# Hymba-style layer on one core: a per-head norm on token columns, and side work of the attention stage laid out over all its units

## Chip, cores and metric

One Trainium2 chip, one of its cores. The metric is the device time of one execution in microseconds (us). The kernel before was timed in three runs: 2853.06, 2857.15 and 2857.38 us, median 2857.15 us.

## What is computed

One decoder layer over 512 prompt tokens and 8 sample tokens (one new token each, with 2048 past tokens in pages of a key/value cache), width 2048. RMSNorm; one input projection split into differential attention (8 heads of 128, two softmax maps of 64 each per head) and a Mamba-2 mixer (16 heads, convolution of width 4 over 12 tiles of 128 channels, then SiLU); both outputs joined, an output projection, a squared-ReLU MLP, a gated per-layer embedding and a final norm. The parts that matter here:

```python
w = p[:, :, 0] - lam * p[:, :, 1]                    # two softmax maps
o = einsum('bhqk,bkhd->bqhd', w, v)
o = rmsnorm(o, w_sub, 1e-5) * (1.0 - lam_init)       # per head, over its 128 features
xbc = silu(b + sum(xpad[:, j:j + t] * w[j] for j in range(4)))
dt = softplus(dt_raw + dt_bias)
g = y * silu(z)
```

## The kernel before, in words

All five engines run one program each, in an order written out by hand, and meet through semaphores. The work falls into stages. Up to about 600 us the input projection runs, with the key pages of the sample tokens beside it on GpSimd. From 604 us on the attention stage runs, then the chunked scan of the Mamba mixer (to about 935 us), then output projection, MLP, embedding and gate, in which TensorE is fed by weight slabs.

The attention stage is a loop over s, written out on TensorE, VectorE and ScalarE alike. Unit s is head s // 4 and block s % 4 of 128 queries; there are UN = 32. The units are pipelined over iterations. In iteration s TensorE issues, in this order: the two score products of unit s (`scores`, L1331), the page product s + 4 (`page_values`, L1278: one lot of four sample value pages times its placed softmax weights, into banks 6 and 7), the turned weights of unit s - 2 (`turn`, L1340), and at s % 4 == 3 the value product of the head that is complete (`values`, L1349, into bank 5). VectorE: `biased(s)` (adds the distance penalty and takes the maximum, L1810; at the first block of a head it makes that head's penalty row, L1804), `inverse(s-1)` (L1818), `weights(s-2)` (L1824), `place(s+5)` (L1831, puts page weights into the stationary operand), and then side work. ScalarE: `a_exp(s)` (L676), `a_second(s-1)`, `a_wcopy(s-3)` (L692), and its share of the side work. Exp, sigmoid, square root and logarithm live in different function tables, and a change between them is an ACT_TABLE_LOAD in the rows; copies, squares and scaled copies need none.

A page lot goes into one of three buffers. The DMA queue (SyncE, L473) loads lot u when page product u - 3 is done. Behind lot 27 it loads z back from memory into the room of the third buffer (L507, 2 MB; it waits for page product 25), and lots 28 to 31 have two buffers. It then waits for 7 normed heads (L514) and loads the first sample states.

Side work in the loop before the change:

- Head norm. ScalarE copies head h out of bank 5 at s = 4h + 8 (`a_out`, L698) and squares it into hq (L742). TensorE sums over the 128 features with a product by ones, at s = 4h + 9 (`head_sum`, L1358), so that the sum stands in all 128 partitions, 512 columns wide. ScalarE takes the root at s = 4h + 10 (`head_root`, L728, Sqrt), VectorE the reciprocal of 128x512 (L1868) and the product with the output and the gain (L1871) at s = 4h + 11 (`head_norm`). TensorE's next `values` waits for the root. Heads 0 to 6 go this way in the loop; head 7 and the sample tokens are normed behind it.
- Convolution. Tile j: first tap on ScalarE (`a_tap`, L707) at s = j + 3, three taps on VectorE (`taps`, L1847) at s = j + 4, sigmoid on ScalarE in pairs at even s from 6 to 16 (`a_sigmoid`, L720), product on VectorE in pairs at odd s (`silu`, L1860).
- dt. Six pieces on VectorE (`dt_step`, L1876 to L1909) at s = 6, 8, 10, 12, 13 and 15, on 16 partitions of 520 columns; piece 3 has a reciprocal (L1892). ScalarE adds an exponential at 7, a logarithm at 9 and an exponential at 15.
- z. Eight tiles: sigmoids in pairs at s = 24, 26, 28, 30 (L724), products in pairs at s = 25 to 31 (L1863).

From s = 33 on VectorE makes the x rows (`x_rows`, L1913) out of the convolved tiles, into the room in which the sigmoids' buffer eb lies.

The few lines on which the order hangs, from TensorE's loop and VectorE's:

```python
def values(h):
    pe.wait_ge(a_wt, 4 * (h + 1))
    if h >= 1:
        pe.wait_ge(n_rt, h)
...
link(dve.reciprocal(q_, q_))
stt_(o_, o_, gcol[:, G_SUB:G_SUB + 1], q_, ALU.mult, ALU.mult).then_inc(n_o, 1)
...
if j == 0 and used is not None:
    sp.wait_ge(s_vu, at(used, 3, i))
```

## Time and profile before

| | us |
|---|---|
| median of three runs | 2857.15 |
| the profiled execution's own time | 2856.58 |
| span of its profile | 2854.8 |
| TensorE busy (share of the span) | 2687.3 (94%) |
| VectorE busy | 1332.4 (47%) |
| ScalarE busy | 777.8 (27%) |
| GpSimd busy | 585.9 (21%) |
| DMA, value pages | 128 issues of 512.0 KB, 5.9 us from issue to landing |

The profile is of one execution. Times in a row are microseconds from the span's start unless marked ns. In a row of instructions in order of time the first figure is the start, the second the busy time of the merged group, x the number of records, and a bracket gives the idle time before it and what ended that. A plain fp32 product leaves two records, a transpose one. The granted clock (PEclk) is given as a share of the full one, so 1.0 is 2.4 GHz and 0.5 is 1.2 GHz. A DMA share of 1.0 is all 16 engines busy.

### The profile page before, as it was taken

To read this page: it belongs to the slowest core of one execution; us is meant where nothing else is said; L and a number is where in the kernel's file an instruction comes from. 1 tells how busy PE (TensorE), PEld (TensorE's weight loads), DVE (VectorE), ACT (ScalarE), POOL (GpSimd) and SP (SyncE) were. 2 spreads that over 40 slices of the span, in tenths; PEclk is the share of its full clock that TensorE was granted. 3 is DMA by queue.
4 is the path that set the end of the run, shared out by engine and by line. 5 is a ranking of instruction groups with operands and counts; after the bars stand their busy time and mean duration, and the time that the engine had idled before them with its cause. 6 is when DMAs were issued, how large, how long until landed. Compare 5 with 4: busy or idle time off the path is not lost.

```text
span 2854.8 us, 50050 instructions
## 1 busy us (share of the span) xinstructions
PE 2687.3 (94%) x21661; PEld 2563.3 (90%) x21661; DVE 1332.4 (47%) x1501; ACT 777.8 (27%) x967; POOL 585.9 (21%) x290
## 2 busy tenths in 40 slices
PE   7999999966767999999999999999999999999998
PEld 7999999922245999999999999999999999999998
DVE  4277777629668323433333333343343333336433
ACT  3111111137643213222222222222222222223222
POOL 0098999200036010100000000001000000002322
PEclk9999999989867999999999999999999999999999
DMA  4388898398713222333333333323333233322233
GB/s 131 111 282 269 281 300 287 121 372 347 287 52 109 92 81 77 102 97 97 104 97 97 96 97 104 97 91 110 97 103 98 90 103 97 102 91 88 90 96 113
DMA packets 294895, 396.42 MB, mean 139 GB/s; under 512 B 14773, under 2 KB 256051, under 8 KB 292982
## 3 DMA queue, kind: packets, MB, share of 16 engines
q1 hardware_dynamic: 271688, 380.23, 40.8%
q10 hardware_dynamic: 22990, 13.01, 1.5%
q8 instruction: 170, 2.79, 0.4%
q14 instruction: 47, 0.39, 0.0%
HBM read 377.71 MB, written 15.58 MB: 138 GB/s over the span
## 4 chain that ended last, share of the span: by engine, by line
PE 80%; DVE 7%; POOL 5%; DMA 4%; issue 2%; ACT 1%; SPq 1%; ACTq 0%; DVEq 0%; POOLq 0%
PE ps L1178 25%; PE ps L1180 25%; PE ps L1183 25%; POOL kpage L1027 3%; DMA kpage<-in_cache_k 1%; DMA vpage<-in_cache_v 1%; DVE wl L1653 1%; PE ps L1278 1%; POOL dl L1072 1%; DVE hq L1868 1%; PE ps L1541 1%; DVE yb L1847 1%; DVE se L1810 1%; POOL bx L1080 1%; DMA xs<-in_x_sample 0%
## 5 line engine op out<-in xcount | busy, mean ns | idle before, releaser
L1178 PE MATMUL ps<-uh,wh 128*128 128x260 f32 x4512 | 1184.8, 284 | 19.3 <-DVE wl L1653 13.8
L1180 PE MATMUL ps<-ul,wh 128*128 128x260 f32 x4512 | 1180.7, 283 | 0.0
L1653 DVE TENSOR_TENSOR wl<-raw,wh 128x1024 fp32r<-128x1024 f32 (+1 forms) x418 | 579.8, 1387 | 1248.0 <-ACT wh L607 1247.9
L607 ACT ACTIVATE wh<-raw 128x1024 fp32r<-128x1024 f32 (+1 forms) x418 | 440.7, 1055 | 1803.8 <-PE ps L1183 1758.2
L1183 PE MATMUL ps<-uh,wl 128*128 128x260 f32 x4512 | 907.9, 283 | 0.0
L1178 PEld LDWEIGHTS ps<-uh,wh 128*128 128x128 f32 x4512 | 853.4, 189 | 21.8 <-DVE wl L1653 10.1
L1180 PEld LDWEIGHTS ps<-ul,wh 128*128 128x128 f32 x4512 | 851.5, 189 | 0.0
L1183 PEld LDWEIGHTS ps<-uh,wl 128*128 128x128 f32 x4512 | 696.6, 189 | 0.0
L1178 PE MATMUL ps<-hh,wh 128*128 128x260 f32 x2048 | 536.6, 283 | 0.0
L1180 PE MATMUL ps<-hl,wh 128*128 128x260 f32 x2048 | 534.5, 282 | 0.0
L1183 PE MATMUL ps<-hh,wl 128*128 128x260 f32 x2048 | 410.6, 282 | 0.0
L1027 POOL TENSOR_TENSOR kpage<-kpage,qbc 128x1024 f32<-128x1024 f32 x128 | 356.4, 2817 | 157.8 <-DMA kpage<-in_cache_k 157.5
L1178 PEld LDWEIGHTS ps<-hh,wh 128*128 128x128 f32 x2048 | 385.7, 188 | 2.5 <-DVE pj L2134 2.5
L1180 PEld LDWEIGHTS ps<-hl,wh 128*128 128x128 f32 x2048 | 385.3, 188 | 0.0
L1183 PEld LDWEIGHTS ps<-hh,wl 128*128 128x128 f32 x2048 | 314.6, 188 | 0.0
L1101 POOL TENSOR_TENSOR stm<-stm,ecol 128x1024 f32<-128x1024 f32 x8 | 16.2, 2029 | 1272.1 <-DMA stm<-in_state_ssm 1092.4
L1720 DVE TENSOR_REDUCE sc<-kpage 128x16 f32<-128x1024 f32 x128 | 154.5, 1213 | 75.4 <-POOL kpage L1027 75.4
L2134 DVE TENSOR_TENSOR pj<-pj,ps 128x1040 f32<-128x1040 f32 x128 | 157.5, 1230 | 0.0
L1087 POOL TENSOR_TENSOR acc<-acc,sq 128x520 f32<-128x520 f32 x20 | 27.0, 1351 | 443.9 <-ACT sq L856 190.4
L1278 PE MATMUL ps<-vpage,zpad 128*32 128x512 f32 x512 | 71.1, 677 | 39.5 <-DMA vpage<-in_cache_v 37.0
L1278 PEld LDWEIGHTS ps<-vpage,zpad 128*32 128x32 f32 x512 | 15.7, 117 | 77.1 <-issue 68.5
L1340 PEld LDWEIGHTS ps<-ident,se 128*128 128x128 f32 x80 | 10.7, 168 | 68.7 <-DVE se L1824 61.2
(333 smaller groups left out, 1532.1 us busy)
## 6 DMA issues: line engine op xcount, KB each, us to landing
kpage<-in_cache_k SPq DMA_DIRECT2D x128, 512.0 KB, 4.8
vpage<-in_cache_v SPq DMA_DIRECT2D x128, 512.0 KB, 5.9
raw<-in_w_up SPq DMA_DIRECT2D x128, 512.0 KB, 3.7
raw<-in_w_down SPq DMA_DIRECT2D x128, 512.0 KB, 3.4
raw<-in_w_in SPq DMA_DIRECT2D x88, 512.0 KB, 4.6
raw<-in_w_out SPq DMA_DIRECT2D x32, 512.0 KB, 3.5
raw<-in_w_ple_gate SPq DMA_DIRECT2D x32, 512.0 KB, 3.4
xt<-in_x_prompt SPq DMA_DIRECT2D x8, 1024.0 KB, 9.1
```

Source lines behind the costliest of these rows:

```text
L607: A(wh[:, c % 2, 0:elems], raw[:, c % 2, 0:elems], ACT.Copy).then_inc(hi_ready, 1)
L1027: pool.tensor_tensor(kpage[:, s], kpage[:, s], qbc[:, b], ALU.mult).then_inc(s_km, 1)
L1072: pool.tensor_tensor(dl[h % 4], dl[h % 4], cbt[:, g], ALU.mult).then_inc(f_m, 1)
L1080: pool.tensor_tensor(bx, stt[:, t % 2], bcc[:, t // 4], ALU.mult).then_inc(g_c, 1)
L1178: mm(ps[:, bank + 2 * m + f, 0:HALF], h_, xh[:, f * HALF:(f + 1) * HALF], start=st, stop=False)
L1180: mm(ps[:, bank + 2 * m + f, 0:HALF], h_, xl[:, f * HALF:(f + 1) * HALF], start=False, stop=False)
L1183: z = mm(ps[:, bank + 2 * m + f, 0:HALF], l_, xh[:, f * HALF:(f + 1) * HALF], start=False, stop=en)
L1278: last = mm(ps[32 * j:32 * j + 32, 6 + f, :], zpad[:, n % 2, j, w0:w0 + 32], vpage[V_SET[n]][:, j, f * 512:(f + 1) * 512], start=False, st ...
L1541: mm(ps[:, b + f, a0 - f * HALF:a1 - f * HALF], x_, ident[:, a0 - lo_c:a1 - lo_c], start=False, stop=False)
L1653: tt(wl[:, c % 2, 0:elems], raw[:, c % 2, 0:elems], wh[:, c % 2, 0:elems].bitcast(F32), ALU.subtract).then_inc(lo_ready, 1)
L1720: dve.tensor_reduce(sc[:, pg // PAGES, pg % PAGES, :], kpage[:, pg % 4].rearrange("p (c n) -> p c n", n=DK), AX, ALU.add)\
L2134: tt(x_, x_, group_view(g + j), ALU.add).then_inc(group_free, 1)
```

## The change

The head norm of heads 0 to 6 is computed on token columns. TensorE multiplies each block of 128 tokens of hq by one column of ones, which leaves the sums as 128 tokens x 4 columns (`token_sums_of_head`, at s = 4h + 9). ScalarE takes the root of these 4 columns into a new buffer hrc (s = 4h + 10), VectorE their reciprocal in the same iteration, and TensorE spreads the inverse back over all partitions with four products of the broadcast column and the identity (`inverse_spread`, at s = 4h + 11, between the scores and the page product). VectorE multiplies output, gain and spread inverse straight out of bank 5 in that iteration, ahead of `place` and the taps. The semaphore of the normed heads counts two a head. The next head's `values` waits for this last product instead of the root. Head 7 and the sample tokens stay as they were.

The side work gets other places: convolution tile j at s = 2j + 3 (first tap) and 2j + 4 (taps), sigmoids in pairs at s = 8, 12, ... 28, products in pairs at s = 9, 13, ... 29; dt pieces at s = 5, 9, 13, 17, 21, 25, with ScalarE's logarithm at 11 and last exponential at 22; z's sigmoids four at a time at s = 30 and 32, their products at s = 31 and 32. The buffer oacc (sample output) moves to the room of the high weight halves, since the taps now use its old room for longer.

```diff
--- before.py
+++ after.py
@@ -147,6 +147,7 @@
         ptab = const("ptab", [NB * PAGES], I32)
         rsum = const("rsum", [3, 2])
         halfs = const("halfs", [2])
+        hrc = const("hrc", [QB])
 
         xt = sb("xt", [QB, D_MODEL], F32, "PJ")
         xs = sb("xs", [D_MODEL], F32, "PJ", 32768)
@@ -238,7 +239,7 @@
         fst = sb("fst", [8, NS], F32, "UH", 49152)
         zpad = sb("zpad", [2, 4, 40], F32, "XX", 16384)
         wnew = sb("wnew", [P], F32, "XX", 17664)
-        oacc = sb("oacc", [AW], F32, "WL", 4096)
+        oacc = sb("oacc", [AW], F32, "WH", 4096)
         yb = sb("yb", [4, SEQ], F32, "WL")
         eb = sb("eb", [4, T], F32, "UH", 32768)
         hq = sb("hq", [SEQ], F32, "XX", 18176)
@@ -510,7 +511,7 @@
 
             src = d["state_ssm"][0].rearrange("b h p n -> (h p) b n")
             sp.wait_ge(a_t, UN)
-            sp.wait_ge(n_o, NH - 1)
+            sp.wait_ge(n_o, 2 * NH - 2)
             for t in range(2):
                 sp.dma_start(stt[:, t], src[t * P:(t + 1) * P]).then_inc(g_in[t], 16)
             sp.wait_ge(s_vu, 4 * NB)
@@ -723,8 +724,8 @@
                         act.wait_ge(z_in, 16)
                     A(eb[:, j % 4], pj[:, TZ + j - CT, :], ACT.Sigmoid).then_inc(c_e, 1)
 
-            def head_root(h, q_=hq, bank=5, n=SEQ):
-                act.wait_ge(n_s, h + 1)
+            def head_root(h, q_, bank, n=SEQ):
+                act.wait_ge(n_s, h + NH)
                 A(q_[:, 0:n], ps[:, bank, 0:n], ACT.Sqrt, bias=epsc[:, 1:2], scale=1.0 / P).then_inc(n_rt, 1)
 
             for s in range(UN + 7):
@@ -738,16 +739,17 @@
                     h = s // QB - 2
                     a_out(h)
                     if h:
-                        act.wait_ge(n_o, h)
+                        act.wait_ge(n_o, 2 * h)
                     A(hq if h < NH - 1 else hq7, ps[:, 5, :], ACT.Square).then_inc(n_q, 1)
                 if 8 <= s < UN + 4 and s % QB == 2:
-                    head_root(s // QB - 2)
+                    act.wait_ge(n_s, 2 * (s // QB) - 3)
+                    A(hrc, ps[:, 5, 0:QB], ACT.Sqrt, bias=epsc[:, 1:2], scale=1.0 / P).then_inc(n_rt, 1)
 
                 if s == 7:
                     act.wait_ge(d_v, 1)
                     A(sp5[1][0:NSH], sp5[1][0:NSH], ACT.Exp, scale=-1.0).then_inc(d_s, 1)
                     A(hcol[0:NSH, 2:3], hcol[0:NSH, 1:2], ACT.Exp).then_inc(d_s, 1)
-                if s == 9:
+                if s == 11:
                     act.wait_ge(d_v, 2)
                     A(sp5[3][0:NSH], sp5[2][0:NSH], ACT.Ln).then_inc(d_s, 1)
                 if s == 31:
@@ -762,17 +764,17 @@
                         act.wait_ge(e_t, g + 4)
                         A(btok[:, :, g, :], ps[:, 6 + g, :].rearrange("p (c n) -> p c n", c=QB), ACT.Copy)\
                             .then_inc(e_bc, 1)
-                if s == 15:
+                if s == 22:
                     act.wait_ge(d_v, 3)
                     A(ecat[0:NSH, 0:NB], sp5[4][0:NSH, SEQ:T], ACT.Exp).then_inc(d_s, 1)
-                if 3 <= s < CT + 3:
-                    a_tap(s - 3)
-                if s % 2 == 0 and 6 <= s < CT + 6:
-                    a_sigmoid(s - 6)
-                    a_sigmoid(s - 5)
-                if s % 2 == 0 and 24 <= s < 32:
-                    a_sigmoid(CT + s - 24)
-                    a_sigmoid(CT + s - 23)
+                if s % 2 and 3 <= s < 2 * CT + 3:
+                    a_tap(s // 2 - 1)
+                if s % QB == 0 and 8 <= s < 2 * CT + 8:
+                    a_sigmoid(s // 2 - 4)
+                    a_sigmoid(s // 2 - 3)
+                if s in (30, 32):
+                    for j in range(4):
+                        a_sigmoid(CT + 2 * (s - 30) + j)
                 if s == 4:
                     act.wait_ge(c_dv, 1)
                     A(csr, pj[:, TX:TX + CT, SEQ:T], ACT.Sigmoid).then_inc(c_de, 1)
@@ -828,7 +830,7 @@
                     dec_square(0)
 
             act.wait_ge(f_y, NSH)
-            act.wait_ge(n_o, NH + 1)
+            act.wait_ge(n_o, 2 * NH)
             for t in range(NH):
                 A(uh[:, t], pj[:, TQ + t, :], ACT.Copy).then_inc(z_h, 1)
                 if t == 0:
@@ -1344,7 +1346,7 @@
             def values(h):
                 pe.wait_ge(a_wt, 4 * (h + 1))
                 if h >= 1:
-                    pe.wait_ge(n_rt, h)
+                    pe.wait_ge(n_o, 2 * h)
                 for k in range(QB):
                     last = mm(ps[:, 5, k * P:SEQ], vtok[:, k, h * P:(h + 1) * P],
                               wt[:, h % 2, k, k * P:SEQ], start=(k == 0), stop=(k == QB - 1))
@@ -1352,14 +1354,31 @@
 
             pe.wait_ge(s_vso, 3)
 
-            def head_sum(h, q_=hq, bank=5, n=SEQ):
+            def head_sum(h, q_, bank, n=SEQ):
 
                 pe.wait_ge(n_q, h + 1)
                 mm(ps[:, bank, 0:n], ones, q_[:, 0:n], start=True, stop=True).then_inc(n_s, 1)
+
+            def token_sums_of_head(h):
+
+                pe.wait_ge(n_q, h + 1)
+                for q in range(QB):
+                    last = mm(ps[:, 5, q:q + 1], hq[:, q * P:(q + 1) * P], ones[:, 0:1], start=True, stop=True)
+                last.then_inc(n_s, 1)
+
+            def inverse_spread(h):
+
+                pe.wait_ge(n_o, 2 * h + 1)
+                for q in range(QB):
+                    last = mm(ps[:, 5, q * P:(q + 1) * P], hrc[:, q:q + 1].to_broadcast([P, P]), ident,
+                              start=True, stop=True)
+                last.then_inc(n_s, 1)
 
             for s in range(UN + 5):
                 if s < UN:
                     scores(s)
+                if 11 <= s < UN + 4 and s % QB == 3:
+                    inverse_spread(s // QB - 2)
                 if s < UN - 4:
                     page_values(s + 4)
                 if 2 <= s < UN + 2:
@@ -1408,7 +1427,7 @@
                         last.then_inc(e_t, 1)
                 if s >= 9 and s % QB == 1:
                     pe.wait_ge(a_oc, s // QB - 1)
-                    head_sum(s // QB - 2)
+                    token_sums_of_head(s // QB - 2)
 
             for g in range(2):
                 for c in range(QB):
@@ -1936,6 +1955,11 @@
                     inverse(s - 1)
                 if 2 <= s < UN + 2:
                     weights(s - 2)
+                if 8 <= s < UN + 4 and s % QB == 3:
+                    h = s // QB - 2
+                    o_ = pj[:, TQ + h, 0:SEQ]
+                    dve.wait_ge(n_s, 2 * h + 2)
+                    stt_(o_, o_, gcol[:, G_SUB:G_SUB + 1], ps[:, 5, :], ALU.mult, ALU.mult).then_inc(n_o, 1)
                 if s + 5 < 4 * NB:
                     place(s + 5)
                 if s == 3:
@@ -1950,16 +1974,16 @@
                 if s == 5:
                     dve.wait_ge(c_de, 1)
                     link(tt(xnew, xnew, csr, ALU.mult))
-                if 4 <= s < CT + 4:
-                    taps(s - 4)
-                if s % 2 and 7 <= s < CT + 7:
-                    silu(s - 7)
-                    silu(s - 6)
-                if s % 2 and 25 <= s < 33:
-                    silu(CT + s - 25)
-                    silu(CT + s - 24)
-                if s in (6, 8, 10, 12, 13, 15):
-                    dt_step((6, 8, 10, 12, 13, 15).index(s))
+                if s % 2 == 0 and 4 <= s < 2 * CT + 4:
+                    taps(s // 2 - 2)
+                if s % QB == 1 and 9 <= s < 2 * CT + 9:
+                    silu((s - 9) // 2)
+                    silu((s - 7) // 2)
+                if s in (31, 32):
+                    for j in range(4):
+                        silu(CT + 4 * (s - 31) + j)
+                if s in (5, 9, 13, 17, 21, 25):
+                    dt_step(s // 4 - 1)
                 if s == 28:
                     dve.wait_ge(s_vu, 4 * NB)
                     dve.tensor_copy(oacc.rearrange("p (f n) -> p f n", f=2), ps[:, 6:8, :])\
@@ -1971,12 +1995,14 @@
                                     ps[:, 7, 0:64].rearrange("p (h b) -> p h b", h=NH)).then_inc(s_dor, 1)
                 if s == 31:
                     columns()
+                if s == 33:
+                    dve.wait_ge(c_m, JOBS)
                 if 33 <= s < 37:
                     for t in (2 * (s - 33), 2 * (s - 33) + 1):
                         x_rows(t)
-                if 8 <= s < UN + 4 and s % QB == 3:
-                    h = s // QB - 2
-                    head_norm(h, pj[:, TQ + h, 0:SEQ], hq)
+                if 8 <= s < UN + 4 and s % QB == 2:
+                    dve.wait_ge(n_rt, s // QB - 1)
+                    dve.reciprocal(hrc, hrc).then_inc(n_o, 1)
             for g in range(2):
                 dve.wait_ge(e_cb, g + 1)
                 dve.tensor_copy(cbt[:, g], ps[:, 3 + g, :].rearrange("p (c n) -> p c n", c=QB)).then_inc(e_cbc, 1)
@@ -2004,7 +2030,7 @@
             for s in range(10):
                 if s in (1, 2):
                     if s == 2:
-                        dve.wait_ge(n_o, NH + 1)
+                        dve.wait_ge(n_o, 2 * NH)
                     lo(SL_OUT + s - 1)
                 for h in (2 * s, 2 * s + 1):
                     if h < NSH:
```

## Rows read from the trace of the kernel before

**Rows 1.** Busy time by stretch, engine by engine; last PEclk, DMA share, GB/s

```profile
640.00:675.00 35.00, 23.91 (x152) 8.84 (x149) 32.89 (x89) 31.71 (x62) 0.00 (x0) 0.97 1.03 416
675.00:730.00 55.00, 36.90 (x202) 13.69 (x201) 47.79 (x115) 38.52 (x77) 0.00 (x0) 0.83 0.75 273
730.00:775.00 45.00, 31.86 (x190) 11.84 (x192) 24.77 (x80) 29.73 (x66) 0.00 (x0) 0.92 0.95 370
775.00:845.00 70.00, 49.36 (x233) 31.34 (x225) 48.06 (x92) 33.74 (x64) 14.40 (x14) 0.74 0.16 46
1000.00:1100.00 100.00, 100.00 (x826) 99.01 (x826) 24.50 (x20) 20.18 (x19) 10.43 (x8) 1.00 0.26 80
```

**Rows 2.** Waits of the DMA queue, 600 to 800: us in total, times, longest

```profile
SPq L473 <- PE ps L1278: 33.1, 9, 7.8
```

**Rows 3.** TensorE in order of time: page products 8, 15, 25 and 31

```profile
632.78 3.64 PE L1278 MATMUL ps<-vpage,zpad 128*32 128x512 f32 x16 [2.91 <-DMA vpage<-in_cache_v]
...
668.08 1.92 PE L1278 MATMUL ps<-vpage,zpad 128*32 128x512 f32 x16 [0.81 <-DMA vpage<-in_cache_v]
...
736.66 1.92 PE L1278 MATMUL ps<-vpage,zpad 128*32 128x512 f32 x16
...
774.52 1.92 PE L1278 MATMUL ps<-vpage,zpad 128*32 128x512 f32 x16 [1.84 <-DMA vpage<-in_cache_v]
```

**Rows 4.** The DMA queue in order of time: z's load

```profile
740.60 0.39 SPq L507 DMA_DIRECT2D pj<-z_scr  x1
```

**Rows 5.** Groups by line and shape, 600 to 830: busy us, mean ns | idle before

```profile
L1868 DVE RECIPROCAL hq<-hq 128x512 f32<-128x512 f32 x7 | 23.4, 3343 | 0.0
...
L707 ACT ACTIVATE yb<-pj,gcol,cwcol 128x512 f32<-128x512 f32 x12 | 9.6, 803 | 2.1 <-DVE pj L1860 2.1
...
L1847 DVE SCALAR_TENSOR_TENSOR yb<-pj,cwcol,yb 128x511 f32<-128x511 f32 x12 | 9.0, 747 | 1.0 <-ACT yb L707 1.0
...
L1818 DVE RECIPROCAL rsum<-sums 128x2 f32<-128x2 f32 x32 | 5.1, 158 | 0.0
...
L724 ACT ACTIVATE eb<-pj 128x520 f32<-128x520 f32 x8 | 4.6, 628 | 0.0
...
L1892 DVE RECIPROCAL sp<-sp 16x520 f32<-16x520 f32 x1 | 3.4, 3384 | 0.0
```

**Rows 6.** ScalarE in order of time: units 8, 9 and 10

```profile
655.26 0.40 ACT L676 ACTIVATE se<-se,nmx 128x128 f32<-128x128 f32 x1 [0.78 <-DVE nmx L1814]
...
662.46 0.51 ACT L676 ACTIVATE se<-se,nmx 128x256 f32<-128x256 f32 x1
...
664.23 1.28 ACT L752 ACT_TABLE_LOAD   x1
...
668.18 0.62 ACT L676 ACTIVATE se<-se,nmx 128x384 f32<-128x384 f32 x1
...
670.39 1.28 ACT L728 ACT_TABLE_LOAD   x1
671.68 0.69 ACT L728 ACTIVATE hq<-ps,epsc 128x512 f32<-128x512 f32 x1
```

**Rows 7.** TensorE in order of time: turned weights, scores, eight small products

```profile
729.29 0.44 PE L1340 MATMUL ps<-ident,se 128*128 128x128 f32 x2 [0.56 <-DVE se L1824]
...
731.82 0.49 PE L1331 MATMUL ps<-pj 64*128 64x128 f32 x4
...
824.96 1.95 PE L1415 MATMUL ps<-pj 128*128 128x128 f32 x16
```

**Rows 8.** VectorE in order of time: scores 8 and 28, weights 31, x rows

```profile
654.50 0.29 DVE L1810 CUSTOM_DVE_ANT_0 se<-ps,alibi 128x128 f32<-128x128 f32 x1
...
780.89 0.29 DVE L1810 CUSTOM_DVE_ANT_0 se<-ps,alibi 128x128 f32<-128x128 f32 x1
...
812.34 0.75 DVE L1824 SCALAR_TENSOR_TENSOR se<-se,rsum 128x512 f32<-128x512 f32 x1 [0.26 <-ACT se L682]
...
823.12 1.28 DVE L1913 TENSOR_TENSOR xd<-ps,dtk 128x512 f32<-128x512 f32 x2
```

## The prediction, made before the changed kernel ran

> **What bounds the kernel now.** I read the share of busy time by slices first, then the busy times of chosen stretches, then who waits for whom, and last the instructions in order of time on each engine. Behind 1000 us TensorE is busy for the whole of each stretch [rows 1], and nothing of the change lies there. The change lies in the attention stage, 604 to 845 us, where TensorE is busy for some 70% of the time [rows 1]: its 32 units run in step with 32 lots of sample value pages, each 4 x 512 KB = 2.10 MB. Two things take turns at the head. From 640 to 675 us the transfers move 416 GB/s at a DMA share of 1.03, so they are the limit: page product 8 starts at 632.78 and product 15 at 668.08 [rows 3], 35.30 / 7 = 5.04 us a lot, and 2.10 MB in 5.04 us is again 416 GB/s. From 675 to 730 us they move only 273 GB/s, and from 730 to 775 us 370 [rows 1]. The DMA queue then waits for TensorE, 33.1 us in nine waits [rows 2]: the page product that frees a buffer is late, because the weights before it in TensorE's order are late on VectorE. VectorE is busy 47.8 of 55 us there and 32.9 of 35 us before [rows 1]. Transfer time lost: 55 x (1 - 273/416) = 18.9 us and 45 x (1 - 370/416) = 5.0 us. So no more than 23.9 us can be had before product 31; behind it (775 to 845 us, DMA share 0.16) latencies count.
>
> **Part 1, the compact head norm (heads 0 to 6).** Removed from VectorE: 7 reciprocals of 128x512, 3.34 us each, 23.4 us [rows 5]. Added: 7 reciprocals of 4 columns at 0.16 us (that of 2 columns [rows 5]; they can't be free, and the first bound above is the 3.34 us of the long one). TensorE gets four products of one column in place of one of 512, and the spreading of the inverse, four products 128x128; eight such take 1.95 us [rows 7], so 0.98 us a head. ScalarE's root of 4 columns costs between nothing and the 0.69 us of the 512-column one [rows 6]; I take 0.69, the side against the change. The table loads around it stay.
>
> New waits: the spreading stands ahead of the page product in every fourth unit, and waits for a reciprocal that waits for a root, which comes behind a table load. Is the ring that this makes slower than the transfers? One turn is four units: reciprocal 0.16, spreading 0.98, page product 1.92 [rows 3], turned weights, head values and the first scores of the next unit 731.82 - 729.29 + 0.25 (half of the scores' 0.49) = 2.78 [rows 7], biased scores to exponential 655.26 - 654.50 = 0.76 [rows 6, 8], ScalarE's unit with output copy, square, two sigmoids and two table loads 662.46 - 655.26 = 7.20 less the 0.80 of a first tap that moves to odd units [rows 5, 6] = 6.40, the next unit 664.23 - 662.46 + 0.80 = 2.57, then exponential to the root's end 671.68 + 0.69 - 668.18 = 4.19 [rows 6]. Sum 19.76 us, against 4 x 5.04 = 20.16 us for the pages. It fits, by 0.4 us. The new wait of the next head's values for the norm's last product costs nothing: that product follows the weights for which TensorE waits anyway; without this cover it is under 0.8 us.
>
> On ScalarE's table loads rows and page differ. The load at 670.39 takes 1.28 us and the root behind it starts at 671.68, 0.01 us later [rows 6]. The Trainium skill's page "ScalarE: Activation LUTs", section "What ACT_TABLE_LOAD costs", has a drain of about 1.38 us beside the 1.28 us; by it the ring, with three loads in it, would be about 4.1 us longer and bind at 23.9 us. The rows show no such drain, and the sum goes by them; rival 4 says what a dearer load would do.
>
> **Part 2, the dealing.** Taps cost 3 x 0.75 us of VectorE a tile [rows 5]. In units 4 to 15, twelve tiles become six, four of the six dt pieces' unit numbers rise, and two long reciprocals go: 13.4 + 6.7 us and about 9 us of dt work leave a stretch of some 60 us in which VectorE was full. They come back in units 16 to 26, where the tiles add 13.4 us, but 23.4 us of reciprocals have gone in all. The worst clump is dt piece 3, now in unit 17: its reciprocal of 3.38 us [rows 5] with two products of about a tap's 0.75 us, some 3.5 us beyond the slack of its slot; piece 5 in unit 25 some 1.5 us. Each is shorter than one lot, and three buffers hide it. If they did not, 5.0 us.
>
> **Pages after the change.** Product 15 is now behind the first spreading: exponential 8 at 655.26 + 6.40 + 2.57 + 4.19 + 0.16 + 0.98 = 669.6 us, 1.5 us later than now, which the buffers take. By the ring, product 31 starts at 669.6 + 4 x 19.76 + 5.0 = 753.6 us. By the transfers: product 25 at 668.08 + 10 x 5.04 = 718.5 us. Now z's load leaves 740.60 - 736.66 = 3.94 us after that product's start [rows 3, 4] and product 31 starts 774.52 - 740.60 = 33.92 us after the load, a stretch set by z's 2.1 MB and by two buffers instead of three. That gives 718.5 + 3.9 + 33.9 = 756.4 us. The transfers bind: 774.5 - 756.4 = **18.1 us earlier**. Bounds: 23.9 us if they never idle; 13.1 us if the 5.0 us of clumps is lost.
>
> **The tail.** Four terms. (a) Biased scores 28 start 780.89 - 774.52 = 6.37 us after product 31 [rows 3, 8]; without the reciprocal TensorE sets it, 1.92 + 2.78 = 4.70: -1.7. (b) Unit 31 loses 3.34 and gains two z products at a tap's 0.75 [rows 5]: -1.8. (c) Unit 32 now has the last four z tiles in front of weights 31: about three 512-column passes of ScalarE at 0.63, a load of 1.28, four sigmoids at 0.63 [rows 5, 6], the last product 0.75 = 6.4, less 1.2 of VectorE's own work there: +5.2. (d) From weights 31 at 812.34 to the last x rows at 823.12 [rows 8] 3.34 go, while reciprocal, spreading and head values (some 2.1) enter the chain: between -1.2 and 0, I take -0.6. Together +1.1, bounds -3 (if c overlaps) and +5. The oacc buffer moved to another place costs nothing: that region is idle until the first output weights; the state loads wait for the same head as now.
>
> **Sum.** -18.1 + 1.1 = -17.0 us. The profiled execution took 2856.58 us (span 2854.8), so 2839.6 us; it lies 0.57 us below the median of the runs shown (2857.15), so **2840 us**. A measurement of this kernel can tell about 0.2%, 5.7 us, from no change.
>
> **Rivals.** (1) *TensorE's clock binds the ring.* A page product takes 3.64 us at 632.78 and 1.92 us at 668.08 [rows 3]: 1.2 GHz against 2.4 GHz after waits. At the low level the 0.98, 1.92 and 2.78 us of the ring nearly double, +5.3 us a turn, 25.1 us. For: the granted clock was 0.83 from 675 to 730 us. Against: 0.97 from 640 to 675 us, when pages set the pace [rows 1]. Low in half the turns: product 31 at 753.6 + 10.6 = 764.2 us, gain 10.3 - 1.1, **2848 us**.
> (2) *The pages can't come faster.* Between products 15 and 31, 16 lots and z's load came in 106.4 us, 335 GB/s; if that were the memory's rate, nothing is gained and the tail adds 1: **2858 us**. Against: 416 GB/s for 35 us on end [rows 1] and nine waits of the queue for TensorE [rows 2]. The Trainium skill's page "DMA: Bandwidth & Descriptors", section "Specifications", has a limit of about 358 GB/s of HBM for one core; by it 17 lots take 99.6 us and the result would be about 2851 us. The 416 GB/s is above it.
> (3) *Slower: the spreading blocks the pages.* At unit 11 TensorE reached its page product at 668.08 while the root ended at 672.37 [rows 3, 6]. If the queue stood 4.3 + 0.16 + 0.98 = 5.4 us at each of the five heads before product 31 and no buffer hid it, 27 us are added to the transfers' 756.4: 783.6 us, **2867 us**. It decides from 18.1 / 5 = 3.6 us a head. Against: in the ring's sum three page products of a turn of four don't stand behind the spreading, and two lots stand ready.
> (4) *A table load is dearer than its row*, because it empties ScalarE first, some 1.4 us each: product 31 at 669.6 + 4 x (19.76 + 4.1) + 5.0 = 770.0 us, gain 4.5 - 1.1, **2854 us**. This is what the Trainium skill's page "ScalarE: Activation LUTs" would give. Against: the 0.01 us of [rows 6].
>
> **How the numbers follow.** Forecast 0.74 (2832 to 2845), rival 1 0.13, rival 2 0.07 (a third of it at the faster end), rival 3 0.05, rival 4 0.01. Low end: 23.9 us and a tail of -1: 2832. High end: 13.1 us with a tail of +5 is 2849, and rival 1 with the mean tail 2848; a little more of a tail gives 2851. Outside lie rivals 2 to 4 and the edges, 0.18. Faster by over 0.2%: 0.74 + 0.13 + 0.03 (of rival 2 and the edges) = 0.90; within: 0.05; slower: 0.05.
>
> **What would show it.** Pages: a rate near 416 GB/s from 675 to about 740 us, product 31 near 756 us, the DMA queue's waits for TensorE well below 33 us. Norm: seven reciprocals of 4 columns near 0.16 us, spreading near 0.98 us a head. Tail: a stretch of 5 us between inverse 31 and weights 31 with ScalarE in four sigmoids; the distance from product 31 to the first y work about 1 us longer than now. Wrong: the page product waits for the spreading in most heads, the rate stays below 350 GB/s, or VectorE still is the one that TensorE waits for in units 16 to 26.

## The result, and the profile of the changed kernel

The changed kernel takes 2849.05 us (median of 20 executions, 2844.46 to 2855.59), the kernel before 2857.08 (20 executions, 2852.36 to 2860.65) beside it: ratio 0.9974, 95% interval 0.9967 to 0.998. It is faster by 8.0 us by the medians and 7.4 by the ratio, where 17 were forecast.

The profiled execution took 2854.89 us (span 2853.1), 5.8 us above its median, so its total can't be set against that of the one before. Its stage can. In all profiles of this study the start of the stage differs by up to 6 us (the first page product starts between 577.8 and 583.9 us) with the same code ahead of it, and the time from the rows of b (L1425) to the end is the same within 3 us (2028.6 to 2031.5). So two distances are compared throughout:

- the **front**, from page product 3 to page product 31: before 599.97 to 774.52, 174.6 us; after 602.97 to 768.74, 165.8 us; forecast 756.4 - 599.97 = 156.4 us;
- the **tail**, from page product 31 to the rows of b: before 774.52 [rows 3] to 823.87, 49.4 us; after 768.74 to 822.96, 54.2 us; forecast 1.1 us more than before, 50.5.

Busy time by stretch of the changed kernel, columns as in [rows 1]:

```profile
640.00:675.00 35.00, 26.25 (x175) 10.25 (x175) 23.12 (x76) 23.57 (x54) 0.00 (x0) 0.95 1.02 414
675.00:730.00 55.00, 44.30 (x277) 19.83 (x277) 39.56 (x116) 40.92 (x86) 0.00 (x0) 0.88 0.93 357
730.00:775.00 45.00, 33.03 (x205) 14.22 (x197) 30.50 (x101) 31.01 (x66) 0.00 (x0) 0.89 0.76 294
775.00:845.00 70.00, 51.59 (x231) 36.23 (x231) 38.49 (x85) 34.96 (x64) 14.44 (x14) 0.69 0.15 46
```

The middle stretch went from 273 GB/s [rows 1] to 357, not to 416, and VectorE from 47.8 of 55 us to 39.6. Who the DMA queue waits for, 600 to 800 us, as in [rows 2]:

```profile
SPq L474 <- PE ps L1280: 24.3, 9, 5.6
```

The wait for TensorE went from 33.1 to 24.3 us: 8.8 us less, which is what the front gained. TensorE in order of time around the page products 15, 19, 23 and 31:

```profile
672.27 1.16 PE L1373 MATMUL ps<-ident,hrc 128*128 128x128 f32 x8 [2.05 <-DVE hrc L2005]
673.36 1.92 PE L1280 MATMUL ps<-vpage,zpad 128*32 128x512 f32 x16
...
693.44 2.07 PE L1373 MATMUL ps<-ident,hrc 128*128 128x128 f32 x8 [2.04 <-DVE hrc L2005]
695.44 3.43 PE L1280 MATMUL ps<-vpage,zpad 128*32 128x512 f32 x16
...
715.67 0.48 PE L1342 MATMUL ps<-ident,se 128*128 128x128 f32 x1 [3.75 <-DVE se L1843]
716.08 2.08 PE L1333 MATMUL ps<-pj 64*128 64x512 f32 x4
719.10 2.07 PE L1373 MATMUL ps<-ident,hrc 128*128 128x128 f32 x8 [0.95 <-DVE hrc L2005]
721.11 2.54 PE L1280 MATMUL ps<-vpage,zpad 128*32 128x512 f32 x16
...
768.74 1.92 PE L1280 MATMUL ps<-vpage,zpad 128*32 128x512 f32 x16
```

L1373 is the spreading of the inverse, L1280 the page product. None of the four page products shown waits for a page: each follows the row ahead of it at once. Product 15 to 19 took 22.08 us and 19 to 23 took 25.67, where the ring was to take 19.76 and four lots take 20.16. Two things stand in these rows. TensorE waits 3.75 us for weights at 715.67, and its spreadings and page products run at two speeds: 1.16 and 1.92 us, or 2.07 and 3.43. VectorE, which is what the 3.75 us wait for:

```profile
708.93 3.38 DVE L1911 RECIPROCAL sp<-sp 16x520 f32<-16x520 f32 x1
...
713.79 0.56 DVE L1829 CUSTOM_DVE_ANT_0 se<-ps,alibi 128x384 f32<-128x384 f32 x1
```

That is dt piece 3, and behind it the next biased scores. The two new small operations by form, 600 to 830 us:

```profile
L746 ACT ACTIVATE hrc<-ps,epsc 128x4 f32<-128x4 f32 x7 | 1.8, 264 | 1.4 <-PE ps L1366 1.3
...
L2005 DVE RECIPROCAL hrc<-hrc 128x4 f32<-128x4 f32 x7 | 1.2, 178 | 9.1 <-ACT hrc L746 9.1
```

The tail, first VectorE, then ScalarE, then TensorE in order of time:

```profile
800.78 0.16 DVE L1837 RECIPROCAL rsum<-sums 128x2 f32<-128x2 f32 x1
...
805.32 2.53 DVE L1882 TENSOR_TENSOR pj<-pj,eb 128x520 f32<-128x520 f32 x4 [3.60 <-ACT eb L725]
807.77 0.75 DVE L1843 SCALAR_TENSOR_TENSOR se<-se,rsum 128x512 f32<-128x512 f32 x1
...
822.21 1.29 DVE L1932 TENSOR_TENSOR xd<-ps,dtk 128x512 f32<-128x512 f32 x2 [3.83 <-PE ps L1418]
```

```profile
803.36 1.28 ACT L725 ACT_TABLE_LOAD   x1
804.65 2.21 ACT L725 ACTIVATE eb<-pj 128x520 f32<-128x520 f32 x4
```

```profile
808.57 1.11 PE L1342 MATMUL ps<-ident,se 128*128 128x128 f32 x4 [5.37 <-DVE se L1843]
...
817.34 4.40 PE L1351 MATMUL ps<-wt,vtok 128*128 128x512 f32 x8 [0.93 <-DVE pj L1962]
```

From inverse 31 at 800.78 to weights 31 at 807.77 it is 6.99 us, with the four z products and their 3.60 us wait for ScalarE between them. Behind that TensorE has stood 5.37 us, and its value products take 4.40 us. The same eight in the kernel before took 2.40 us:

```profile
818.27 2.40 PE L1349 MATMUL ps<-wt,vtok 128*128 128x512 f32 x8
```

### The profile page after: what moved, and what is told of

It is laid out like the page before. It is cut to its first block, busy times and chain, and to the rows that moved or that the text cites. A ratio compares the mean times of both kernels' runs of the same rounds, so it can differ in the third digit from the quotient of the medians.

```text
span 2853.1 us, 50245 instructions
## 1 busy us (share of the span) xinstructions
PE 2700.4 (95%) x21759; PEld 2579.1 (90%) x21759; DVE 1316.9 (46%) x1501; ACT 772.4 (27%) x965; POOL 581.8 (20%) x290
## 3 DMA queue, kind: packets, MB, share of 16 engines
q1 hardware_dynamic: 271688, 380.23, 40.2%
## 4 chain that ended last, share of the span: by engine, by line
PE 80%; POOL 5%; DVE 5%; DMA 4%; issue 2%; SPq 2%; ACT 2%; ACTq 0%; DVEq 0%; POOLq 0%
PE ps L1180 26%; PE ps L1182 25%; PE ps L1185 25%; POOL kpage L1029 4%; DMA kpage<-in_cache_k 2%; DMA vpage<-in_cache_v 1%; PE ps L1280 1%; DVE wl L1672 1%; POOL dl L1074 1%; SPq L470 1%; PE ps L1560 1%; POOL bx L1082 1%; SPq L474 1%; DMA xs<-in_x_sample 0%; ACT wh L608 0%
## 5 line engine op out<-in xcount | busy, mean ns | idle before, releaser
L1672 DVE TENSOR_TENSOR wl<-raw,wh 128x1024 fp32r<-128x1024 f32 (+1 forms) x418 | 586.9, 1404 | 1248.1 <-ACT wh L608 1248.0
L1280 PE MATMUL ps<-vpage,zpad 128*32 128x512 f32 x512 | 76.0, 720 | 37.2 <-DMA vpage<-in_cache_v 37.1
L1280 PEld LDWEIGHTS ps<-vpage,zpad 128*32 128x32 f32 x512 | 16.3, 121 | 73.1 <-issue 70.6
L1829 DVE CUSTOM_DVE_ANT_0 se<-ps,alibi 128x128 f32<-128x128 f32 (+3 forms) x64 | 28.8, 488 | 72.1 <-PE ps L1333 72.1
```

Source lines behind the costliest of these rows:

```text
L1280: last = mm(ps[32 * j:32 * j + 32, 6 + f, :], zpad[:, n % 2, j, w0:w0 + 32], vpage[V_SET[n]][:, j, f * 512:(f + 1) * 512], start=False, st ...
L1672: tt(wl[:, c % 2, 0:elems], raw[:, c % 2, 0:elems], wh[:, c % 2, 0:elems].bitcast(F32), ALU.subtract).then_inc(lo_ready, 1)
L1829: dve.tensor_tensor_reduce(se[:, u % 3, c, 0:n], ps[:, (2 * u + c) % 3, 0:n], alibi[:, x0:x0 + n], 1.0, LOW, ALU.add, ALU.max, nmx[:, u % ...
```

## The experiments

Seventeen runs. The kernel before was timed again beside each group (2857.04 us for e1 to e4, 2857.94 for e5 to e8, 2859.37 for e9 to e11, 2860.59 for e12 and e13), so ratios are what compares groups; e14 to e17 are one execution each. Front and tail are of the one profiled execution of each run:

| kernel | front | tail | median us | ratio to before [95%] |
|---|---|---|---|---|
| before | 174.6 | 49.4 | 2857.08 | |
| changed | 165.8 | 54.2 | 2849.05 | 0.9974 [0.9967, 0.998] |
| e1 norm alone | 171.5 | 42.3 | 2848.83 | 0.9969 [0.9957, 0.9981] |
| e2 dealing alone | 160.5 | 56.6 | 2847.31 | 0.9966 [0.9957, 0.9976] |
| e3 page product first | 160.8 | 56.0 | 2848.25 | 0.9967 [0.9955, 0.9979] |
| e4 z products behind weights | 165.1 | 54.7 | 2848.64 | 0.9973 [0.9962, 0.9983] |
| e5 dealt to unit 23, z back | 161.1 | 42.5 | 2837.07 | 0.9934 [0.9921, 0.9948] |
| e6 e5, page product first | 161.1 | 46.3 | 2838.84 | 0.9936 [0.9922, 0.9949] |
| e7 e1 with the z block | 171.6 | 52.5 | 2857.29 | 0.9998 [0.9989, 1.0007] |
| e8 ten products in the tail | 164.8 | 52.5 | 2849.11 | 0.9971 [0.9958, 0.9983] |
| e9 five products in the tail | 165.4 | 48.9 | 2846.85 | 0.9952 [0.994, 0.9964] |
| e10 e5 with seven products | 160.1 | 40.2 | 2838.19 | 0.9925 [0.9912, 0.9939] |
| e11 dt reciprocal in four | 156.8 | 50.1 | 2846.87 | 0.9953 [0.994, 0.9966] |
| e12 e11 and e9 | 155.7 | 49.2 | 2843.92 | 0.9945 [0.9932, 0.9958] |
| e13 e5, dt reciprocal in two | 165.5 | 43.2 | 2838.03 | 0.992 [0.9907, 0.9934] |
| e14 e11 again | 158.0 | 52.4 | one, 2849.04 | |
| e15 e11 a third time | 156.5 | 54.4 | one, 2842.82 | |
| e16 changed again | 166.5 | 50.0 | one, 2847.56 | |
| e17 e13 again | 164.5 | 43.2 | one, 2840.38 | |

**The two parts alone.** e1 keeps the compact norm and puts the side work back to its old units; e2 keeps the new units and the old norm.

```diff
 e1:  -                if s % 2 == 0 and 4 <= s < 2 * CT + 4:
      -                    taps(s // 2 - 2)
      +                if 4 <= s < CT + 4:
      +                    taps(s - 4)
...
```

> Only the compact head norm, side work where it was before. Ring theory (one turn of root, reciprocal, spreading, page product, head values and next scores now sets the pace, and a turn that is late is not made up): VectorE keeps twelve tiles in units 4 to 15, the two long reciprocals there go, and each later turn has the spreading ahead of its page product; product 31 some 5 us earlier than in the kernel before, time 2853 us. Transfer theory (pages bind once VectorE is relieved): product 31 some 10 us earlier, 2847 us.

> Only the new places of the side work, with the 512-column reciprocal of 3.34 us kept in each head. Ring theory: TensorE's page products are not behind the norm, so the pages gain from the relief of units 4 to 15, but the reciprocals come on top of taps in the later units; the tail holds weights 31 as in the changed kernel. 2851 us. Transfer theory: the pages bind from unit 4 to about unit 20, 2845 us. If the dealing is the whole of the gain, 2849 us or less.

The norm alone gives 3.0 us in the front and 7.1 in the tail; the dealing alone gives 14.1 in the front (174.6 - 160.5) and takes 7.2 back in the tail. Neither expectation of e1 fits both its numbers: its front gained less than either theory had (5 and 10 us), its median is near the transfer theory's, by a tail that neither had. e2's 2847.31 us lies between its two theories (2845 and 2851) and fits its third sentence, that the dealing is the whole of the gain. Each part alone is worth about what both together are: with the dealing done, the norm makes the front 5.3 us longer (160.5 to 165.8), not shorter.

**The order in the ring.** e3 lets the page product go ahead of the spreading.

```diff
+                if s < UN - 4:
+                    page_values(s + 4)
                 if 11 <= s < UN + 4 and s % QB == 3:
                     inverse_spread(s // QB - 2)
-                if s < UN - 4:
-                    page_values(s + 4)
```

> The changed kernel with the page product ahead of the spreading in TensorE's order. Ring theory: 1.9 us (3.4 at the low clock) leave each turn that was 22.1 and 25.7 us, product 31 some 5 us earlier, 2844 us. Transfer theory: nothing to gain, 2849 us.

The front is 160.8, that of e2 without the new norm, so in these profiles those 5 us are the page product's wait behind the spreading. The total moved by 0.8 us by the medians and 2.0 by the ratios, within its uncertainty. A longer tail in this profile (56.0) takes 1.8 of the 5 us back; why the medians don't show the rest is open. In e3 too TensorE waits for the weights behind dt piece 3 (711.03, 3.75 us).

**The z block.** e7 is e1 with the z sigmoids at 30 and 32 and the products at 31 and 32. It also has the changed kernel's wait for all products of convolution and z ahead of the x rows (s = 33), which e1 leaves out; VectorE never stands for it: the first x rows follow weights 31 at once (812.22, 812.88).

```diff
+                if s in (31, 32):
+                    for j in range(4):
+                        silu(CT + 4 * (s - 31) + j)
-                if s % 2 and 25 <= s < 33:
-                    silu(CT + s - 25)
-                    silu(CT + s - 24)
```

> The kernel with the norm alone (2848.8 us) and only z's work moved to units 30 to 32. Theory that the z block in the tail costs 11.9 us, half by its wait and half by the low clock behind it: from product 31 to the turned b rows 54 us instead of 42.4, less some 2 us that z's pairs leave before product 31: 2858 us. Rival, as forecast: 5 us of wait and nothing behind it, 2852 us.

It costs 10.2 us in the tail (42.3 to 52.5), the front stays (171.5, 171.6), and the median goes from 2848.83 to 2857.29. VectorE in e7, in order of time:

```profile
805.24 0.16 DVE L1837 RECIPROCAL rsum<-sums 128x2 f32<-128x2 f32 x1
...
809.77 2.53 DVE L1882 TENSOR_TENSOR pj<-pj,eb 128x520 f32<-128x520 f32 x4 [3.60 <-ACT eb L725]
812.22 0.75 DVE L1843 SCALAR_TENSOR_TENSOR se<-se,rsum 128x512 f32<-128x512 f32 x1
```

The same 6.98 us as in the changed kernel, against 1.20 us in e1 (808.68 to 809.88). That is 5.8 of the 10.2 us. Another 3.2 lie behind weights 31: the last x rows start 12.44 us later (824.66), in e1 9.23 us (819.11). The last 1.2 lie ahead of inverse 31, which comes 32.4 us behind page product 31, in e1 31.1.

**An order that should have hidden it.** e4 moves the last four z products behind weights 31 and turns the last x rows ahead of the value products.

```diff
-                if s in (31, 32):
+                if s in (31, 33):
                     for j in range(4):
-                        silu(CT + 4 * (s - 31) + j)
+                        silu(CT + 2 * (s - 31) + j)
```

> The changed kernel with the last four z products behind weights 31 on VectorE and the last x rows turned ahead of the last head's values on TensorE. Theory that the tail costs 4.9 us more than before because weights 31 wait 5.8 us for the z products and the x rows wait 3.7 us behind head values at the low clock: the distance from product 31 to the turned b rows falls from 54.2 us to about 48 us, 2844 us. Rival, that what follows (GpSimd's rows, then the states) waits for the z products and the x rows in any case: 2848 us or more.

The theory fell. Weights 31 came 1.20 us behind inverse 31 (803.77, 804.97), but the x rows are written into the room of the sigmoids' buffer, so they now wait for the same z products (808.30), and TensorE stood 4.99 us one step later. The wait was moved, not removed: tail 54.7, median 2848.64 us.

**What the low clock costs.** e8 and e9 give TensorE ten and five products, which nobody reads, in its wait ahead of turn 31.

```diff
+                if s == UN + 1:
+                    pe.wait_ge(a_b, 2 * UN)
+                    for r in range(10):
+                        mm(ps[:, 1, :], ident, vtok[:, r % 4, 0:512], start=True, stop=True)
                 if 2 <= s < UN + 2:
                     turn(s - 2)
```

> The changed kernel with ten extra products of 128x512 whose result nobody reads, on TensorE where it waits for weights 31. Clock theory: they take the 5.4 us of the wait, the clock behind them is 2.4 GHz, and from weights 31 to the last x rows it takes some 9.5 us instead of 14.4: 2845 us. Rival, that VectorE and ScalarE set these 14.4 us: no change, 2849 us.

> The changed kernel with five extra 128x512 products on TensorE (their result is read by nobody) ahead of turn 31, where ten ran 8.75 us in e8 and ended about 3.2 us behind the weights of unit 31. Theory (what TensorE's low clock behind the 5.4 us wait costs is real time, and e8 lost it again by overrunning): five take about 4.4 us, end before the weights are ready, the last rows of x come about 8 us behind turn 31, product 31 to the rows of b takes about 49.4 us, the kernel 2844.5 us. Rival (the wait alone sets the tail; the clock falls again or nothing reaches the total): product 31 to the rows of b stays near 54, the kernel 2849 us.

In e8 they took longer than the wait; TensorE in order of time:

```profile
800.41 8.75 PE L1387 MATMUL ps<-vtok,ident 128*128 128x512 f32 x20
808.99 0.60 PE L1342 MATMUL ps<-ident,se 128*128 128x128 f32 x4
```

From turn 31 to the last x rows it is 817.03 - 808.99 = 8.04 us, against 822.21 - 808.57 = 13.64 in the changed kernel and 8.18 in e1: between these profiles the work behind the wait is 5.5 to 5.6 us dearer at the low clock. e8 lost most of it again by its own products, which ended some 3 us behind the weights, and its median is the changed kernel's. In e9 the five end before the weights are there; 8.27 us follow (806.93 to 815.20), and the tail is 48.9 us, as the theory had it (49.4). The ratio is 0.9952 against 0.9974, some 6 us by it, 2.2 by the medians; the two intervals lie just apart.

**The cause in the front.** e11 takes the 3.38 us reciprocal of dt piece 3 apart, four parts of 130 columns over units 15 to 21. The rest of piece 3 goes with it from unit 17 to 21, piece 4 from 21 to 23, and ScalarE's last exponential from 22 to 24.

```diff
-                    link(dve.reciprocal(U, U))
...
+                if s in (15, 17, 19, 21):
+                    q = (s - 15) // 2
+                    link(dve.reciprocal(U[:, 130 * q:130 * q + 130], U[:, 130 * q:130 * q + 130]))
+                if s in (5, 9, 13, 21, 23, 25):
```

> The changed kernel with the reciprocal of dt piece 3 dealt in four parts of 130 columns over units 15 to 21 and the pieces of dt at 5, 9, 13, 21, 23, 25. Theory (a 3.3 us clump of VectorE between two pages is late work that the ring never makes up): product 3 to product 31 takes about 162 us instead of 165.2, the kernel 2845 us. Rival (other late turns take its place): 165 us and 2849 us.

The front fell by 9 us to 156.8, more than the theory's 3: it is the forecast's 156.4. But the profile was of the fastest of its six executions. e12 (with the five products of e9), e14 and e15 look at the same front again, e16 at the changed kernel's.

> e11 (dt piece 3's reciprocal in four parts) and e9 (five extra products on TensorE in the tail) together. Theory A (e11's short front of 156.7 us, product 3 to product 31, comes from the split itself, and the tail's clock is a cost of its own, so that the two add): front again 156 to 159 us, product 31 to the rows of b about 46 us (50.1 less 4 to 5), median about 2841 us. Theory B (e11's profile caught one of its two fastest executions, 2838.55 of a median of 2846.87, and the front is often longer, by TensorE's clock): front 160 to 165 us with a granted clock near 0.88 from 675 to 730 us, median about 2843 to 2845 us.

> e11 once more, for a second profile of the same program. Theory A (the short front is the split's own, in every execution): product 3 to product 31 again 156 to 158 us, whatever the execution's time. Theory B (it is short only in executions near 2839 us; near 2847 us the front itself is longer): 162 to 165 us if this execution takes about 2847 us.

> e11 a third time, with the same two expectations as e14: product 3 to product 31 in 156 to 158 us whatever the execution's time (theory A), or 162 to 165 us in an execution of about 2847 us (theory B).

> The changed kernel as it is, for a second profile of its own. Its profiled execution took 2854.89 us, 5.8 us above its median. Theory A (its front is 165 us in every execution, and the 5 to 7 us between executions lie in the start of the stage and in the tail's clock): front 165 to 166 us, tail 50 to 54 us. Theory B (the front differs between executions): front 158 to 162 us in an execution of about 2846 us.

Four profiles with the split have a front of 156.8, 155.7, 158.0 and 156.5 us, in executions of 2838.55 to 2849.04 us; five with the reciprocal whole (changed, e4, e8, e9, e16) have 165.8, 165.1, 164.8, 165.4 and 166.5, in executions of 2846.97 to 2857.44 us. So the front belongs to the program (theory A of e14 to e16), and the two programs lie 9 us apart.

How much of that is the split's own is less certain. Its first part runs in unit 15 (690.68 in e15), behind page product 19 (689.00), and up to there both programs have the same instructions in the same order. Yet from product 3 to product 19 the five take 92.3 to 93.9 us and the four 89.1 to 90.0, in the mean 3.6 us less; the other 5.2 us lie behind product 19 (72.5 against 67.3 in the mean). TensorE at page product 13, in the changed kernel and then in e15:

```profile
661.05 3.55 PE L1280 MATMUL ps<-vpage,zpad 128*32 128x512 f32 x16 [2.00 <-DMA vpage<-in_cache_v]
```

```profile
657.16 1.92 PE L1280 MATMUL ps<-vpage,zpad 128*32 128x512 f32 x16 [2.06 <-DMA vpage<-in_cache_v]
```

Behind the same wait for a page it runs at the low clock in one and at the full clock in the other. Why it does so ahead of the edit is not known. Page product 13 is slow in e14 too (3.44 us), whose front is the longest of the four. By 675 us the transfers had lost next to nothing (405 to 416 GB/s from 640 to 675 us in all nine), so without the clump some of the 3.6 us might have been made good; no run shows it. The split's share is 5.2 to 9 us. Busy time by stretch in e15:

```profile
640.00:675.00 35.00, 27.09 (x188) 11.60 (x186) 23.51 (x80) 26.36 (x56) 0.00 (x0) 1.00 1.03 416
675.00:730.00 55.00, 42.49 (x298) 19.34 (x301) 46.42 (x138) 46.86 (x97) 0.00 (x0) 1.00 1.03 413
```

Transfers at 413 GB/s through the whole middle stretch, as the forecast had it, and a granted clock of 1.00 where the changed kernel shows 0.88. In the same stretch the four with the split have 406 to 414 GB/s and 0.94 to 1.00, the five without it 350 to 362 GB/s and 0.84 to 0.88. TensorE in e15 at page product 19:

```profile
687.91 1.16 PE L1373 MATMUL ps<-ident,hrc 128*128 128x128 f32 x8 [2.04 <-DVE hrc L2007]
689.00 1.92 PE L1280 MATMUL ps<-vpage,zpad 128*32 128x512 f32 x16
```

The same 2.04 us wait for the inverse is ahead of it as in the changed kernel at 693.44, but spreading and page product take 3.08 us instead of 5.5. What the medians show of the 9 us is less: 2846.87 (ratio 0.9953, some 6 us below the changed kernel's by it, with intervals that leave 0.3 to 11). In e12 the median is 5.1 us below the changed kernel's and the ratio 0.9945, 8.3 us; against e9, which has the same five products and the reciprocal whole, it is 2.9 and 2.0 us, with intervals that overlap. So the 9 us are shown for the front and not for the total. e12's tail of 49.2 us is 0.9 us below e11's, where 4 to 5 were expected, and 3.2 and 5.2 below those of e14 and e15.

**The best version.** e5 keeps the compact norm, deals the convolution tiles two in three units up to unit 23 and dt every third, and leaves z's pairs where they were.

```diff
-                if s % 2 == 0 and 4 <= s < 2 * CT + 4:
-                    taps(s // 2 - 2)
+                if s % 3 != 0 and 4 <= s < 22:
+                    taps((s - 4) // 3 * 2 + (s - 4) % 3)
...
+                if s % 2 and 25 <= s < 33:
+                    silu(CT + s - 25)
+                    silu(CT + s - 24)
+                if s in (6, 9, 12, 15, 18, 21):
+                    dt_step(s // 3 - 2)
```

> The compact norm with convolution tiles dealt over units 3 to 23 (two in three units), dt pieces at 6, 9, ... 21 and z's pairs back at units 24 to 31. Theory that the change gains some 9 to 14 us before product 31 and gives most of it back because the z block of unit 32 stands before weights 31 and the x rows: product 31 as early as in the changed kernel, and from it to the turned b rows some 42 us as in the run with the norm alone, instead of 54; 2840 us. Rival, that what is won in front is lost behind whatever the order (all four kernels so far lie at 2847 to 2849): 2848 us.

> As the run before it, with the page product ahead of the spreading too. If the ring with the page product in it still costs some 5 us before product 31, 2836 us; if the clumps were the whole of it, 2840 us as without.

> The kernel of e5 (2837.07 us) with four and three extra 128x512 products, read by nobody, on TensorE in units 29 and 30 of the tail, where it waits about 2 us a unit and its rows are 1.7 to 2.1 us instead of 0.9 to 1.2. Theory (the low clock lies on the chain of the last units): 5 to 7 us less minus what the extra products overrun, about 2832 us. Rival (the chain there is ScalarE's and VectorE's, TensorE's low clock is beside it): 2837 us.

> The kernel of e5 with the reciprocal of dt piece 3 in two halves at units 15 and 18 (pieces of dt at 6, 9, 12, 18, 21, 24). Theory A (what is left in e5's front of 161.1 us over the 156.4 of the transfers is the 3.3 us clump in unit 15): front 157 to 158 us, the kernel about 2834 us. Theory B (the rest is TensorE's low clock at the page products and the spreading, which the split leaves as it is): front 160 to 161 us, the kernel 2837 us.

> e13 once more; its profile was of its slowest execution, 2844.11 us of a median of 2838.03, with a front of 165.6 us. Theory A (that front was the execution's, not the program's): 158 to 161 us in an execution of about 2838 us. Theory B (halving the reciprocal made e5's front worse, 161.1 to 165.6 us): 165 us again.

e5 is faster than both kernels: 2837.07 us, 20.9 below the kernel before beside it. It has a front of 161.1 and a tail of 42.5, that of e1. TensorE in e5 at the last value products, at full clock:

```profile
799.24 2.39 PE L1351 MATMUL ps<-wt,vtok 128*128 128x512 f32 x8 [0.93 <-DVE pj L1962]
```

None of its variants is measurably faster. The page product first (e6) leaves the front at 161.1. The extra products of e10 shorten the tail by 2.3 us instead of 5 to 7, and the median doesn't follow. Halving the reciprocal (e13, e17) makes the front longer in both profiles, 165.5 and 164.5, where e13's two theories had 157 to 161, and theory B of e17 is the one that held; the ratio, 0.992, is if anything lower than e5's. Why its front is longer was not found. Against e5 and e10 it loses 1.4 us in the mean ahead of product 19, where again nothing differs in the order, and 3.0 behind it, though from product 19 to 23, where the halves work, both take 22.6 to 22.7 us.

## Why the forecast came out as it did

**The page part: 8.8 us instead of 18.1, and below its bound of 13.1.** The first half of the mechanism was right: the transfers idled for late page products, VectorE's work in units 4 to 15 was the reason, and unloading it brings them back (e2, dealing alone: product 15 to 19 in 20.41 us, before 32.29). The step that failed is the one on the clumps: "Each is shorter than one lot, and three buffers hide it. If they did not, 5.0 us." The reciprocal of dt piece 3 was seen, placed and sized (3.38 us forecast and measured), but hidden by buffers it was not: it was put at nothing, and taking it apart gives 5.2 to 9 us of front, where the prediction had 3.5 for it alone and 5.0 for both clumps if nothing hid them. What failed with it is "It fits, by 0.4 us". The argument from the rows is that buffers make a late turn good only where the next turns run faster than the transfers, and there was no such slack: the turn from product 15 to 19 took 22.08 us in the changed kernel and 21.15 in each of the four profiles with the split, where 19.76 was summed and four lots take 20.16. In e15 the missing 1.4 us are in two terms above all: biased scores to exponential 1.46 us instead of 0.76, behind dt's logarithm and its table loads, which the change moved into unit 11 of ScalarE, and ScalarE's next unit 3.04 instead of 2.57, as it waits for VectorE. The turn behind it took 19.76 in e15.

The other half is the clock: TensorE's 3.75 us wait is followed by scores, spreading and page product at their low-clock durations (2.08, 2.07, 2.54), which is rival 1. Its 2848 us is nearly the result, but its reason is half of it: it had the clock as the ring's own limit, while e15, with the same ring and no clump, shows a granted clock of 1.00 and the forecast's front. That its number came so near is luck in part. The clump by itself against the clock that follows it was not separated; e11 removes both at once.

**The ring's terms.** Reciprocal 0.18 us (0.16 forecast), root 0.26 (0.69 taken), spreading 1.16 at the full clock (0.98) and 2.07 at the low one. The four products of one column take 0.95 us at the full clock. The page product does wait behind the spreading, as rival 3 had it. Counted as rival 3 counts, wait and spreading, it is 3.2, 4.1, 3.0, 3.3 and 1.2 us at the five heads, 3.0 in the mean, instead of 5.4 and its point of decision of 3.6. e3 puts all five at 5 us in the front where the clump stands, so the buffers hid most of it; in e11, without the clump, the same order leaves the front that was forecast.

**The tail: +4.9 us in the profile instead of +1.1, at the bound of +5.** Term (a) was -1.7 and measured -1.3 (biased scores 28 come 773.79 - 768.74 = 5.05 us behind product 31 instead of 6.37). Term (b) was -1.8 and measured -3.3 (biased scores 28 to inverse 31 took 26.99 us, before 30.26). Term (c) was +5.2 and measured +5.8. Term (d), "between -1.2 and 0, I take -0.6", measured +3.7 (weights 31 to the last x rows 14.44 us, before 10.78): it had no price for what TensorE does after standing 5.37 us. At the full clock the same stretch takes 9.23 (e1), 1.55 less than before, so (d) was also too small the other way. By its parts: the norm gives 7.1 us in the tail (e1), where the prediction had 1.7 + 3.34 + 0.6 = 5.6, and the z block takes 10.2 (e7), where it had 5.2 + 2 x 0.75 = 6.7. The second profile of the changed kernel (e16) has a tail of 50.0, near the 50.5 forecast, as its clock came back sooner; that agreement is luck, since its terms missed in both directions.

**The sum.** Front -9 and tail between +0.7 (e16) and +4.9 make -8 to -4; the median says -8.0. The range (2832 to 2851) and the direction held; the gain is less than half of the 17 us forecast. The change does pay, by the dealing in the front and by the norm in the tail, and loses much of it again to the clump of one reciprocal, to the page product's place behind the spreading and to the z block.

**The table load.** By the Trainium skill's page "ScalarE: Activation LUTs", section "What ACT_TABLE_LOAD costs", a drain of about 1.38 us stands beside each load. ScalarE in the changed kernel, unit 10:

```profile
669.86 0.57 ACT L693 ACTIVATE wt<-ps 128x512 f32<-128x512 f32 x1
670.45 1.28 ACT L746 ACT_TABLE_LOAD   x1
671.75 0.26 ACT L746 ACTIVATE hrc<-ps,epsc 128x4 f32<-128x4 f32 x1
```

The load starts 0.02 us behind the copy and the root 0.02 us behind the load, much as in [rows 6], so no drain shows on either side and rival 4 has nothing for it. The Trainium skill's page "DMA: Bandwidth & Descriptors", section "Specifications", has a limit of some 358 GB/s of HBM for one core. It is passed here too: 413 GB/s for 55 us in e15.

## What to carry to other kernels

Before side work is dealt over a pipeline, write the slack of one turn beside the longest single instruction that will stand in it: with 0.4 us of slack a turn by the sum, and none in the rows, a 3.4 us reciprocal was not hidden by three buffers, and cutting it into parts of 0.95 us gave the front back (not in e5's dealing, so try it in place). Before a gain is put down to an edit, look whether the profiles already differ ahead of it. Price a new wait of TensorE twice, once as the wait and once as the work behind it at the low clock. Work that was moved to the end of a stage to fill idle units landed on the chain that sets the end; keep it away from the last iterations, or show row by row what covers it.

## What the hardware showed that was not expected

**The same wait costs differently from one execution to the next.** The wait ahead of turn 31 is 5.37 or 5.38 us in the changed kernel, e7, e11, e14 and e16. After it the value products take 4.40 us in the changed kernel's first profile and 2.40 in the second. TensorE in e16:

```profile
806.96 1.12 PE L1342 MATMUL ps<-ident,se 128*128 128x128 f32 x4 [5.38 <-DVE se L1843]
...
813.45 2.40 PE L1351 MATMUL ps<-wt,vtok 128*128 128x512 f32 x8 [0.93 <-DVE pj L1962]
```

From turn 31 to the last x rows it is 9.35 us there, 9.34 in e11, 11.64 in e7 and 13.64 in the first profile, with the same instructions. The granted clock over the 15 us in question is 0.55 in the first profile and 0.89 in e16:

```profile
808.00:823.00 15.00, 13.15 (x53) 10.83 (x53) 6.01 (x11) 3.23 (x5) 6.17 (x7) 0.55 0.31 93
```

```profile
802.00:817.00 15.00, 8.83 (x52) 7.63 (x52) 8.59 (x15) 6.84 (x11) 6.16 (x6) 0.89 0.15 43
```

A price for the low clock taken from one profile is therefore one of a range, here 1.2 to 5.5 us, and that fits with e9 and e12 gaining less than e8's rows promised.

**Executions of one program fall some 7 us apart.** Of the changed kernel's 20, eleven lie between 2844.46 and 2849.27 us and nine between 2851.64 and 2855.59. The profiles show two places where such a difference arises, the start of the stage (577.8 to 583.9 us) and the tail's clock, while the front of one program repeats within some 2 us. What moves the start was not looked into.
